# FFN block products over the prompt's 1024 tokens in 512 columns, and the 32 samples on column strips

## The chip, the core and the metric

The kernel runs on one core of one Trainium2 chip. The metric is the device time of one execution in microseconds (us). Its engines are TensorE (PE; weight loads PEld), VectorE (DVE), ScalarE (ACT), GpSimd (POOL) and SyncE (SP), which here only issues DMAs.

## The reference

One inference step of a one-layer decoder: a mixing layer (short convolution and gated delta rule), then an FFN with a squared ReLU, then a last RMSNorm, on one prompt of 1024 tokens (behind 16 meta tokens, dropped in the output) and on 8 running sequences of 4 new tokens, 32 "samples". Model width 1024, FFN width 4096, all fp32. The part that matters here:

```python
h = h + concat([y_a, y_b]) @ w_out
u = relu(rmsnorm(h, norm_ffn) @ w_up)      # 1024 -> 4096
h = h + (u * u) @ w_down                   # 4096 -> 1024
y_prompt, y_sample = rmsnorm(hp, norm_final)[:, N_META:], rmsnorm(hs, norm_final)
```

## The kernel before

Up to about 581 us the mixing layer runs; the change does not touch it. Then `hT` holds the residual stream feature-major: 8 tiles of 128 features by 1056 kept tokens, the 32 samples (`NS`) first, then the prompt.

An fp32 product is made as three products of the faster type fp32r: each operand is split into a high and a low part, and high x high, high x low and low x high are summed in PSUM. In the FFN this is combined with a Strassen-like scheme (Winograd's form): a product of 2 x 2 blocks takes 7 block products, `PRODUCTS`, of sums and differences of the blocks. Token halves are two of the block rows: `HALF` is 528 columns, half of the 1056 tokens, samples included. One block product, a *unit*, has four contraction tiles (two in down block 0) and three terms each. A PSUM bank holds 512 fp32 columns, so a unit writes its 528 columns as two `PART`s of 264 into the two banks of a pair: 24 matmuls (12 in block 0), which `product` (L2238) issues.

The up phase takes w_up in 16 pairs of column tiles (`UP_PAIRS`), c = 0 to 15: eight whole products for pair 0, 7 units for each of the others, called (c, x). For each unit ACT copies the weight block into `set_h` (`up_set_high`), POOL subtracts to get `set_l` (`up_low`), four sets ahead of TensorE at most; POOL also makes the sums S1 to S4 out of the raw weights (`up_sum`, `up_difference`, `up_less_own`, `up_rest`), S3 and S4 in place over raw blocks. DVE adds the units' banks into rows of u (`up_rows`), scales them by the inverse norm with the ReLU (`scale_row1`, `scale_row0`), ACT squares them, DVE makes the operand differences T (`turn_u12`, `turn_u34`), and SP sends them to memory and loads the next raw weights (`load_up`, 1 MB).

The down phase takes w_down in blocks of 2, 4, 4 and 4 pairs of contraction tiles (`BLOCKS`), 28 units each, called (b, x, pair); the operands come back from memory, ACT and DVE split them (`op_high`, `op_low`), and DVE adds each unit into `hT` (`down_rows`). The last two pairs go without the scheme: `last_down` makes 24 products (three token groups by eight feature tiles) of 4 x 3 matmuls of 384, 384 and 288 columns; between them finished token tiles are transposed (`turn_h`, 8 transposes each), squared on ACT, normed and sent. Three tiles stay for the end, in the order of `FIN`: two of the prompt and the samples' (32 rows). Their first halves are turned behind product 22, the rest behind product 23.

Each engine has its own instruction stream, in the order in which the code writes it; semaphores alone tie them. SP's DMAs wait in its stream too, so a load behind a send waits for what the send waits for.

In the mixing layer `sample_made`'s products (L2035) already use column strips: fp32 products with 32 columns of weights each, whose outputs are the partitions 32j to 32j + 31 of one bank. For each of 4 heads, 2 x 4 of them are written in the code; each fp32 matmul of the code leaves two records in the trace.

Of the kernel before, what the change touches and what calls it, by code (L numbers as in the profile page):

```python
# [13 lines left out]
P = 128  # L14
# [36 lines left out]
HALF, PART = KEPT // 2, KEPT // 4  # L51
# [14 lines left out]
U_SETS = [(0, i) for i in range(0, len(WHOLE), 2)] + U_SEQ[len(WHOLE):]  # L66
FIRST_BANKS = (0, 1, 0, 2, 3, 1, 3, 2, 0, 1, 0, 2, 3, 2, 1)
# [42 lines left out]
def build(nc, x_prompt, x_sample, state_conv_a, state_conv_qkv, state_ssm, meta_tokens, norm_mix, w_in,  # L110
# [4 lines left out]
    with ctx:  # L115
# [178 lines left out]
        ROW = KEPT * 4  # L294
# [4 lines left out]
        w_up_sum = [place(f"w_up_sum{i}", [P, 4, P], F32, a) for i, a in enumerate(s_at)]  # L299
        w_first_half = place("w_first_half", [P, 2, D], F32, RING)  # L300
# [8 lines left out]
        u_buf = [place(f"u_rows{i}", [P, 2, KEPT], F32, RK + 3 * OPB + 2 * ROW * i) for i in range(2)]  # L309
# [3 lines left out]


        u_h = place("u_last_high", [P, LT, KEPT], F32R, RK + 2 * OPB)
        u_l = place("u_last_low", [P, LT, KEPT], F32R, RK + 3 * OPB)
# [12 lines left out]
        FIN = [t for g in LAST_GROUPS for t in GTILES[g] if t] + [0]  # L329

        FIN_LAST = NT - 3
        FIN_TURN = {KT + 1: 0, KT + 3: 1, KT + 5: 2, 2 * KT + 1: 3, 2 * KT + 2: 4, 2 * KT + 4: 5}
        def halves_turned(r, half):

            return 2 * r + half + 1 if r < FIN_LAST else 2 * FIN_LAST + 3 * half + r - FIN_LAST + 1

# [51 lines left out]
        fin_y = sem("fin_y"); fin_y_act = sem("fin_y_act")  # L388
        out_sent = sem("out_sent"); s_out = sem("s_out"); dve_step = sem("dve_step")
# [36 lines left out]
        def unit_tables():  # L426
# [7 lines left out]
            banks = [(2 * i, 2 * i + 1) for i in pairs]  # L434
# [6 lines left out]

        def unit_pair(u):
            return ps_pair[UNIT_BANKS[u][0] // 2][:, :, 0:PART]
# [28 lines left out]
        def up_part(c, name):  # L472

            mi, kh = {"A11": (0, 0), "A12": (0, 1), "S4": (0, 1), "A21": (1, 0), "S3": (1, 0), "A22": (1, 1)}[name]
# [30 lines left out]
        for b in range(1, len(BLOCKS)):  # L505
            for i, name in enumerate(("S1", "S3", "S2", "S4")):
                for pair in range(PAIRS):
                    S_MADE[b, pair, name] = 4 * (UP_PAIRS - 1) + 4 * PAIRS * b + PAIRS * i + pair + 1

# [146 lines left out]
        def _(sp):  # L656
# [158 lines left out]
            def load_up(c):  # L815
                cols = slice(2 * P * c, 2 * P * c + 2 * P)
# [2517 lines left out]
```

## Time and profile before

| | |
|---|---|
| median of 3 runs | 1266.83 us (1266.21 to 1267.65) |
| the profiled execution | 1266.84 us, of it span 1265.0 us |
| granted TensorE clock, mean | 0.997 |
| busy: PE, DVE, POOL, ACT | 1244.9, 808.5, 654.7, 462.9 us |
| up phase | 581.3 to 916.2 us |
| down phase, blocks 0 to 3 | 916.2 to 1202.7 us |
| last products and their end | 1202.7 to 1265.0 us |

The span reaches from the first instruction to the last. PE's busy time counts a matmul from its start to a modelled end, and neighbours overlap, so start to start is the price of one. In the waits and the timeline, what stands behind an arrow is what ended an engine's idle time.

### The profile page before, as it was taken

Reading aid. Unit: us, or ns where it says so; the run is one execution under the profiler, and the core shown is the slowest. Engines: PE = TensorE matmul, PEld = TensorE weight load, DVE = VectorE, ACT = ScalarE, POOL = GpSimd, SP = SyncE. Lnnn points to the kernel's source line nnn. Section 1 sums busy time; section 2 is a strip of 40 time slices with the busy share of each in tenths; the row PEclk is TensorE's granted clock in tenths of the full one; section 3 lists DMA queues with packets and bytes.
Section 4 is the critical chain, followed back from the end, with each engine's and each line's share of the span. In section 5 each row is a group of like instructions: output and inputs, shape, how many; then the busy total and the mean of one; then the engine's idle time right before and its main releaser. Section 6 shows DMA issues by size and latency. Waiting matters only on the chain.

```text
span 1265.0 us, 23661 instructions
## 1 busy us (share of the span) xinstructions
PE 1244.9 (98%) x9592; PEld 1210.5 (96%) x9592; DVE 808.5 (64%) x1272; ACT 462.9 (37%) x794; POOL 654.7 (52%) x503
## 2 busy tenths in 40 slices
PE   7999999999999999999999999999999999999997
PEld 6999999899999999999999999999999999999997
DVE  6455898536564666646987666565667658566456
ACT  6565654321222213224232333333434433333303
POOL 2422120111121212214889898887889989788701
PEclk9999999999999999999999999999999999999999
DMA  6222673743323323231144344443745452542003
GB/s 203 55 72 75 173 208 76 214 121 92 93 68 97 96 60 94 85 101 35 41 169 165 144 140 151 145 155 127 257 141 205 170 167 72 204 137 70 18 18 121
DMA packets 164717, 152.86 MB, mean 121 GB/s; under 512 B 21095, under 2 KB 141315, under 8 KB 161922
## 3 DMA queue, kind: packets, MB, share of 16 engines
q1 hardware_dynamic: 141634, 138.49, 33.9%
q10 hardware_dynamic: 22976, 12.88, 3.7%
q8 instruction: 76, 1.25, 0.4%
q14 instruction: 31, 0.25, 0.1%
HBM read 104.05 MB, written 47.29 MB: 120 GB/s over the span
## 4 chain that ended last, share of the span: by engine, by line
PE 92%; DVE 3%; issue 2%; POOL 1%; DMA 1%; ACT 1%; SPq 0%; POOLq 0%; DVEq 0%; ACTq 0%
PE banks L2251 15%; PE banks L2254 15%; PE banks L2253 15%; PE banks L1712 11%; PE banks L1714 11%; PE banks L1713 11%; PE banks L2298 1%; PE banks L2299 1%; PE banks L2300 1%; PE banks L2182 1%; PE banks L1898 1%; DMA w_raw<-in_w_in 1%; DVE hT L3144 1%; PE banks L2306 1%; PE banks L1891 1%
## 5 line engine op out<-in xcount | busy, mean ns | idle before, releaser
L1712 PE MATMUL banks<-xn_high,w_high 128*128 128x384 f32 (+1 forms) x672 | 227.5, 339 | 0.9 <-DVE xn_low L2396 0.8
L1714 PE MATMUL banks<-xn_high,w_low 128*128 128x384 f32 (+1 forms) x672 | 219.2, 326 | 0.0
L1713 PE MATMUL banks<-xn_low,w_high 128*128 128x384 f32 (+1 forms) x672 | 219.1, 326 | 0.0
L959 POOL TENSOR_TENSOR w_low<-w_raw,w_high 128x1024 fp32r<-128x1024 f32 x30 | 76.6, 2552 | 231.1 <-ACT w_high L1226 231.1
L2251 PE MATMUL banks<-op_high,set_high 128*128 128x264 f32 x672 | 191.4, 285 | 0.2
L2254 PE MATMUL banks<-op_high,set_low 128*128 128x264 f32 x672 | 191.0, 284 | 0.0
L2253 PE MATMUL banks<-op_low,set_high 128*128 128x264 f32 x672 | 190.6, 284 | 0.0
L3144 DVE TENSOR_TENSOR hT<-hT,banks 128x528 f32<-128x528 f32 x148 | 100.7, 700 | 106.5 <-PE banks L2254 106.0
L1109 POOL TENSOR_TENSOR set_low<-w_up_raw,set_high 128x512 fp32r<-128x512 f32 x79 | 122.6, 1553 | 60.1 <-ACT set_high L1541 60.1
L2251 PE MATMUL banks<-up_high_T,set_high 128*128 128x264 f32 x496 | 141.7, 286 | 1.0 <-POOL up_low_T L1116 0.6
L2254 PE MATMUL banks<-up_high_T,set_low 128*128 128x264 f32 x496 | 141.0, 284 | 0.0
L2253 PE MATMUL banks<-up_low_T,set_high 128*128 128x264 f32 x496 | 140.7, 284 | 0.0
L1712 PEld LDWEIGHTS banks<-xn_high,w_high 128*128 128x128 f32 x672 | 127.4, 190 | 6.7 <-issue 3.6
L1713 PEld LDWEIGHTS banks<-xn_low,w_high 128*128 128x128 f32 x672 | 127.7, 190 | 0.0
L1714 PEld LDWEIGHTS banks<-xn_high,w_low 128*128 128x128 f32 x672 | 127.1, 189 | 0.0
L2251 PEld LDWEIGHTS banks<-op_high,set_high 128*128 128x128 f32 x672 | 126.4, 188 | 0.6 <-DVE op_low L3154 0.3
L2254 PEld LDWEIGHTS banks<-op_high,set_low 128*128 128x128 f32 x672 | 126.6, 188 | 0.0
L2253 PEld LDWEIGHTS banks<-op_low,set_high 128*128 128x128 f32 x672 | 126.5, 188 | 0.0
L2251 PE MATMUL banks<-up_high_B,set_high 128*128 128x264 f32 x408 | 116.6, 286 | 1.9 <-DVE u_rows L3053 1.6
L2254 PE MATMUL banks<-up_high_B,set_low 128*128 128x264 f32 x408 | 116.0, 284 | 0.0
L2253 PE MATMUL banks<-up_low_B,set_high 128*128 128x264 f32 x408 | 115.8, 284 | 0.0
L2251 PEld LDWEIGHTS banks<-up_high_T,set_high 128*128 128x128 f32 x496 | 93.3, 188 | 1.5 <-POOL up_low_T L1116 0.8
(394 smaller groups left out, 3048.6 us busy)
## 6 DMA issues: line engine op xcount, KB each, us to landing
op_raw<-ops_kept SPq DMA_DIRECT2D x21, 1056.0 KB, 4.9
w_up_raw<-in_w_up SPq DMA_DIRECT2D x16, 1024.0 KB, 5.6
ops_kept<-u_rows SPq DMA_DIRECT2D x28, 528.0 KB, 2.8
w_raw<-in_w_in SPq DMA_DIRECT2D x28, 512.0 KB, 4.2
ops_kept<-u_T SPq DMA_DIRECT2D x42, 264.0 KB, 2.1
w_down_half<-in_w_down SPq DMA_DIRECT2D x3, 2048.0 KB, 8.9
w_down<-in_w_down SPq DMA_DIRECT2D x24, 256.0 KB, 4.1
w_raw<-in_w_out SPq DMA_DIRECT2D x8, 512.0 KB, 4.1
```

Source lines behind the costliest of these rows:

```text
L959: pool.tensor_tensor(w_l[n % 2][:, :, :], w_raw[n % 2][:, :, :], w_h[n % 2][:, :, :].bitcast(F32), ALU.subtract).then_inc(w_low, 1)
L1109: pool.tensor_tensor(set_l[s % 4][:, :, :], up_source_at(s), set_h[s % 4][:, :, :].bitcast(F32), ALU.subtract).then_inc(w_low, 1)
L1712: pe.matmul(bank[:, 0:w], w_h[n % 2][:, k, :], hi[:, c0:c0 + w], start=(k == first), stop=False)
L1713: pe.matmul(bank[:, 0:w], w_h[n % 2][:, k, :], lo[:, c0:c0 + w], start=False, stop=False)
L1714: ins = pe.matmul(bank[:, 0:w], w_l[n % 2][:, k, :], hi[:, c0:c0 + w], start=False, stop=(k == last))
L1891: ins = pe.matmul(ps[5][0:c, c * h:c * h + c], kf[:, h, o:o + c], kf[:, h, o:o + c], start=True, stop=True)
L1898: ins = pe.matmul(ps[bank][0:c, c * h:c * h + c], kf[:, h, o:o + c], qf[:, h, o:o + c], start=True, stop=True)
L2182: ins = pe.transpose(ps[6 + m % 2][:, o:o + c], (xs0, xs)[f % 2][0:c, t, :], eye[0:c, 0:c])
L2251: pe.matmul(bank, high[:, j, :], op_high[:, j, cols], start=(j == 0 and not begun), stop=False, skip_group_check=True)
L2253: pe.matmul(bank, high[:, j, :], op_low[:, j, cols], start=False, stop=False, skip_group_check=True)
L2254: ins = pe.matmul(bank, low[:, j, :], op_high[:, j, cols], start=False, stop=(j == n - 1), skip_group_check=True)
L3144: dve.tensor_tensor(hc, hc, both, ALU.add if sign > 0 else ALU.subtract).then_inc(acc_read_dve, 1)
```

## The change

The units cover the prompt only: `HALF` is 512 columns, one matmul into one bank, 12 matmuls a unit (6 in block 0). `last_down` loses the 32 sample columns (its first group in `LAST_COLS` has 256 instead of 288). The samples go through the FFN apart, with raw fp32 weights:

- up: for every two pairs of w_up (`COUPLES`, 8) `sample_up(m)` makes 8 x 4 fp32 products, the samples' 32 columns of `xs_T` as the weights, 128 columns of raw w_up as the moving operand, strip j for the j-th column tile. ACT copies the 128 x 128 result (`sample_copy`), TensorE transposes it (`sample_turn`), DVE scales it with the ReLU (`sample_scale`), ACT squares it (`sample_square`).
- down: the groups `sample_down_half`, `sample_down_rest` (one of each for each block) and `sample_down_last` add all 32 tiles of u into one bank; at the end ACT keeps it, TensorE turns it back in two transposes, DVE adds it to `hT` (`sample_add`).
- as raw weights now have a second reader, S3 and S4 of the up phase get buffers of their own, and SP and POOL wait for the strips (`smp_strips`) before they overwrite raw weights.
- the samples' tile goes first in the last stage, behind product 3, so that two tiles stay for the end.

The order on each engine is written by hand. The diff, cut to its core:

```diff
-HALF, PART = KEPT // 2, KEPT // 4
+HALF, QUARTER = SEQ // 2, KEPT // 4
+COUPLES = UP_PAIRS // 2
-        FIN = [t for g in LAST_GROUPS for t in GTILES[g] if t] + [0]
-        FIN_LAST = NT - 3
-        FIN_TURN = {KT + 1: 0, KT + 3: 1, KT + 5: 2, 2 * KT + 1: 3, 2 * KT + 2: 4, 2 * KT + 4: 5}
+        LAST_COLS = [(NS, 2 * P), (NS + 2 * P, 3 * P), (NS + 5 * P, 3 * P)]
+        FIN = [0] + [t for g in LAST_GROUPS for t in GTILES[g] if t]
+        FIN_LAST = NT - 2
+        FIN_TURN = {3: 0, KT + 1: 1, KT + 3: 2, KT + 5: 3, 2 * KT + 1: 4, 2 * KT + 2: 5, 2 * KT + 4: 6}
-            banks = [(2 * i, 2 * i + 1) for i in pairs]
+            banks = [(2 * i,) for i in pairs]
         def up_source(c, name):
-            return w_up_sum[c % 2][:, :, :] if name in ("S1", "S2") else up_part(c, name)
+            if name == "S4" and c == 1:
+                return w_up_s4_first[:, :, :]
+            if name[0] == "S":
+                return w_up_sum[(c == 1) != (name == "S3")][:, :, :]
+            return up_part(c, name)
             def load_up(c):
+                if c >= 2:
+                    sp.wait_ge(smp_strips, strips_up((c - 2) // 2))
             def up_sum(c):
                 pool.wait_ge(w_load[c % 2], W_UP[c])
+                if c >= 2:
+                    pool.wait_ge(w_low, set_made(U_SET[c - 1, 6 if c > 2 else 2]))
             def down_difference(b, pair):
+                pool.wait_ge(smp_strips, strips_down(b, 0))
             def down_rest(b, pair):
+                pool.wait_ge(smp_strips, strips_down(b, 1))
+            def sample_copy(m):
+                act.wait_ge(smp_strips, strips_up(m))
+                act.activation(us_tok[m % 2][:, :], sample_part(m), ACT.Copy).then_inc(smp_act, 1)
-                for part in range(2):
-                    bank = ps[UNIT_BANKS[u][part]][:, 0:PART]
-                    cols = slice(PART * part, PART * part + PART)
-                    for j in range(n):
-                        pe.matmul(bank, high[:, j, :], op_high[:, j, cols], ...)
+                for j in range(n):
+                    pe.matmul(bank, high[:, j, :], op_high[:, j, :], ...)
...
+            def sample_up(m):
+                pe.wait_ge(w_load[0], W_UP[2 * m])
+                pe.wait_ge(w_load[1], W_UP[2 * m + 1])
+                for k in range(KT):
+                    for j in range(4):
+                        ins = pe.matmul(ps[1][QUAD * j:QUAD * j + QUAD, P * (m % 2):P * (m % 2) + P], xs_T[:, hrow(k), :],
+                                        w_up_raw[j // 2][:, k, P * (j % 2):P * (j % 2) + P], start=(k == 0), stop=(k == KT - 1))
+                ins.then_inc(smp_strips, 1)
+            def sample_turn(m):
+                pe.wait_ge(smp_act, copied(m))
+                pe.transpose(ps[3][:, P * (m % 2):P * (m % 2) + P], us_tok[m % 2][:, :], eye).then_inc(smp_turned, 1)
+            def sample_strips(cols, chunk, weights, first=False, last=False):
+                for j in range(4):
+                    ins = pe.matmul(ps[5][QUAD * j:QUAD * j + QUAD, cols], sample_u(chunk), weights(strip_pair(j)), ...)
+            def sample_down_half(b):
+                pe.wait_ge(w_load[0], HALF_LOADED[b])
+                for k in range(n):
+                    ins = sample_strips(slice(0, 2 * P), 2 * (k0 + k), lambda pair: half[:, k, 2 * P * pair:2 * P * pair + 2 * P], ...)
+            def sample_down_rest(b):
+                pe.wait_ge(w_load[1], A12_LOADED[b])
+                for k in range(n):
+                    for mi in range(2):
+                        ins = sample_strips(slice(P * mi, P * mi + P), 2 * (k0 + k) + 1, lambda pair: parts[mi][:, k, pair, :])
             for i in range(len(WHOLE)):
                 up_whole(i)
+                if i == 2:
+                    sample_up(0)
+                if i == 6:
+                    sample_turn(0)
             for c, x in U_SEQ[len(WHOLE):]:
                 up(c, x)
+                if c % 2 == 0 and x == 1:
+                    sample_up(c // 2)
+                if c % 2 == 0 and x == 3:
+                    sample_turn(c // 2)
+                if (c, x) == (UP_PAIRS - 1, 3):
+                    sample_down_half(0)
             for b, x, pair in D_SEQ:
                 down(b, x, pair)
+                if (b, x, pair) == (0, 0, 0):
+                    sample_down_rest(0)
+                if (b, x, pair) == (0, NP - 1, PAIRS - 1):
+                    sample_down_half(1)
+                if b and (x, pair) == (1, 0):
+                    sample_down_rest(b)
+                if 1 <= b < len(BLOCKS) - 1 and (x, pair) == (NP - 1, 1):
+                    sample_down_half(b + 1)
+                if b == len(BLOCKS) - 1 and (x, pair) == (2, 0):
+                    sample_down_last()
+                if b == len(BLOCKS) - 1 and (x, pair) == (3, 3):
+                    sample_turn_back()
```

## Rows read from the trace of the kernel before

**Rows 1.** The page: engines' busy time; the chain that ended last, by engine.

```profile
PE 1244.9 (98%) x9592; PEld 1210.5 (96%) x9592; DVE 808.5 (64%) x1272; ACT 462.9 (37%) x794; POOL 654.7 (52%) x503
PE 92%; DVE 3%; issue 2%; POOL 1%; DMA 1%; ACT 1%; SPq 0%; POOLq 0%; DVEq 0%; ACTq 0%
```

**Rows 2.** Busy us by stretch: length, PE, PEld, DVE, ACT, POOL; clock, DMA, GB/s.

```profile
581.30:642.30 61.00, 58.20 (x464) 56.75 (x463) 51.41 (x52) 24.44 (x37) 46.98 (x32) 1.00 0.18 62
642.30:916.20 273.90, 273.89 (x2256) 273.90 (x2257) 178.18 (x189) 94.02 (x129) 234.57 (x150) 1.00 0.47 161
957.30:1202.70 245.40, 245.19 (x2018) 244.81 (x2017) 154.24 (x166) 97.55 (x111) 215.55 (x134) 1.00 0.36 125
609.20:642.60 33.40, 30.60 (x245) 29.79 (x244) 28.52 (x24) 8.70 (x13) 33.40 (x23) 1.00 0.23 83
```

**Rows 3.** Timeline of PE, up phase: start, duration, engine, line, operation, tiles, shape.

```profile
651.12 0.28 PE L2251 MATMUL banks<-up_high_B,set_high 128*128 128x264 f32 x1
...
895.84 0.28 PE L2251 MATMUL banks<-up_high_B,set_high 128*128 128x264 f32 x1
```

**Rows 4.** Timeline of PE: ends of two runs of 384 columns.

```profile
45.82 0.34 PE L1712 MATMUL banks<-xn_high,w_high 128*128 128x384 f32 x1
...
54.01 0.34 PE L1714 MATMUL banks<-xn_high,w_low 128*128 128x384 f32 x1
...
1202.74 0.34 PE L2298 MATMUL banks<-u_last_high,w_last_high 128*128 128x384 f32 x1
...
1221.70 0.34 PE L2298 MATMUL banks<-u_last_high,w_last_high 128*128 128x384 f32 x1
```

**Rows 5.** Timeline of PE around a group of column strips.

```profile
205.86 0.34 PE L1714 MATMUL banks<-xn_high,w_low 128*128 128x384 f32 x1
206.13 1.96 PE L2035 MATMUL banks<-S_sample,wq_sample 128*32 128x128 f32 x64
...
208.30 0.34 PE L1713 MATMUL banks<-xn_low,w_high 128*128 128x384 f32 x1
```

**Rows 6.** That line's records: count, min/median/max ns, first and last start.

```profile
L2035 PE MATMUL banks<-S_sample,wq_sample x64: 272/273/298, 206.1 to 207.8; 128*32 128x128 f32 x64
```

**Rows 7.** Timeline of PE around eight transposes, last stage.

```profile
1248.66 0.29 PE L2300 MATMUL banks<-u_last_high,w_last_low 128*128 128x288 f32 x1
1248.79 1.04 PE L2306 MATMUL banks<-c_main,hT 128*128 128x128 f32 x8
...
1249.80 0.29 PE L2299 MATMUL banks<-u_last_low,w_last_high 128*128 128x288 f32 x1
```

**Rows 8.** Waits, 975 to 995 us: waiter, releaser: us in total, times, longest.

```profile
PEld banks L2251 <- DVE op_low L3154: 0.3, 1, 0.3
```

**Rows 9.** Timeline of PE, first product of unit (2, 4), idle time before it.

```profile
642.31 0.36 PE L2251 MATMUL banks<-up_high_B,set_high 128*128 128x264 f32 x1 [1.56 <-DVE u_rows L3053]
```

**Rows 10.** Timeline, pair 4: ACT's square behind set 5; last matmul of unit (4, 3).

```profile
678.90 1.09 ACT L1593 ACTIVATE u_rows<-u_rows 128x1056 f32<-128x1056 f32 x1 [0.66 <-DVE u_rows L3110]
...
683.05 0.28 PE L2254 MATMUL banks<-up_high_T,set_low 128*128 128x264 f32 x1
```

**Rows 11.** Timeline of SP's queue, loads of w_first_12.

```profile
906.89 1.82 SPq L867 DMA_DIRECT2D w_first<-in_w_down  x2
```

**Rows 12.** DMA issues: what, queue, operation, count, KB each, median us to landing.

```profile
out<-y_tok SPq DMA_DIRECT2D x8, 512.0 KB, 2.6
...
w_first<-in_w_down SPq DMA_DIRECT2D x4, 256.0 KB, 4.6
...
out<-y_tok SPq DMA_DIRECT2D x1, 128.0 KB, 2.1
```

**Rows 13.** Timeline of the end, behind the last product.

```profile
1257.06 0.60 ACT L1679 ACTIVATE y_squares<-banks 128x512 f32<-128x512 f32 x1 [1.74 <-PE banks L2306]
...
1258.82 1.15 ACT L1697 ACTIVATE y_tok<-y_tok,rx 128x1024 f32<-128x1024 f32 x1
...
1262.32 0.34 SPq L930 DMA_DIRECT2D out<-y_tok  x1
```

More of the change, by code:

```diff
@@ L308, in build @@
         assert 2 * OPB + 32768 <= 16 * SLOT and s_at[1] + 2048 <= R1
-        u_buf = [place(f"u_rows{i}", [P, 2, KEPT], F32, RK + 3 * OPB + 2 * ROW * i) for i in range(2)]
+        u_buf = [place(f"u_rows{i}", [P, 2, SEQ], F32, RK + 3 * OPB + 2 * ROW * i) for i in range(2)]
         assert 3 * OPB + 4 * ROW <= 16 * SLOT
@@ L2256, in product @@
-                ins.then_inc(acc_done, 1)
+                n, bank = high.shape[1], unit_bank(u)
+                for j in range(n):
+                    pe.matmul(bank, high[:, j, :], op_high[:, j, :], start=(j == 0 and not begun), stop=False,
+                              skip_group_check=True)
+                    pe.matmul(bank, high[:, j, :], op_low[:, j, :], start=False, stop=False, skip_group_check=True)
+                    ins = pe.matmul(bank, low[:, j, :], op_high[:, j, :], start=False, stop=(j == n - 1),
+                                    skip_group_check=True)
@@ new lines, in sample_turn @@
+            def sample_turn(m):
+                pe.wait_ge(smp_act, copied(m))
+                if m >= 2:
+                    pe.wait_ge(smp_dve, scaled(m - 2))
+                pe.transpose(ps[3][:, P * (m % 2):P * (m % 2) + P], us_tok[m % 2][:, :], eye).then_inc(smp_turned, 1)
+            def sample_strips(cols, chunk, weights, first=False, last=False):
+                for j in range(4):
+                    ins = pe.matmul(ps[5][QUAD * j:QUAD * j + QUAD, cols], sample_u(chunk), weights(strip_pair(j)),
+                                    start=first, stop=last, skip_group_check=True)
+                return ins
@@ new lines, in sample_down_half @@
+            def sample_down_half(b):
+                k0, n = BLOCKS[b]
+                pe.wait_ge(w_load[0], HALF_LOADED[b])
+                pe.wait_ge(smp_act, squared((2 * (k0 + n) - 1) // 4))
+                half = w_down_half if b else w_first_half
+                for k in range(n):
+                    ins = sample_strips(slice(0, 2 * P), 2 * (k0 + k), lambda pair: half[:, k, 2 * P * pair:2 * P * pair + 2 * P],
+                                        first=(b == 0 and k == 0))
+                ins.then_inc(smp_strips, 1)
@@ L2258, in up_whole, with sample_turn_back @@
+            def sample_turn_back():
+                pe.wait_ge(smp_act, squared(COUPLES - 1) + 1)
+                for half in range(2):
+                    ins = pe.transpose(ps[7][:, P * half:P * half + P], down_tok[:, half, :], eye)
+                ins.then_inc(smp_turned, 1)
             def up_whole(i):
@@ L3085, in whole_rows @@
                 u, row = U_UNIT[0, i], i // 4
-                both, right = unit_pair(u), split(u_half(0, row, 1))
+                both, right = unit_bank(u), u_half(0, row, 1)
                 dve.wait_ge(acc_done, done(u))
@@ L3090, in whole_rows @@
                 elif i % 4 == 2:
-                    ins = dve.tensor_copy(split(u_half(0, row, 0)), both)
+                    ins = dve.tensor_copy(u_half(0, row, 0), both)
                 else:
@@ L3254, in _ @@
                         last_u_low(2 * (x - 4) + pair - 2)
+                    if b == len(BLOCKS) - 1 and (x, pair) == (4, 0):
+                        sample_add()
             def last_rows(q):
```

172 lines of the change are left out of this document (127 added, 45 removed).

## The prediction

> **What bounds the kernel now.** I read the head of the page first: TensorE is busy 98% of the span, and the chain that ended last lies on it for 92% [rows 1]. So a microsecond taken from or given to TensorE counts, unless it is in a stretch where TensorE waits. Next the busy time by stage. From 581.3 (first up product) to 642.3 us TensorE lacks 2.8 us of 61.0, and from 609.2 to 642.6 POOL has not one idle moment: that stretch runs at POOL's pace. After it TensorE has next to none (0.01 us up to 916.2, where the down products begin, 0.2 us from 957.3, their block 1, to 1202.7, where the last products begin), and POOL has room (234.6 of 273.9 us, 215.6 of 245.4) [rows 2]. So the sum is made from 642.3 us on, on TensorE's queue; what lies before is judged by POOL.
>
> **The gap between products.** A matmul's own duration overlaps its neighbours, so the price is start to start. At 264 columns: from the first product of pair 3 (651.12) to the first of pair 15 (895.84) lie 12 x 7 units of 24, 2016 matmuls: 244.72 / 2016 = 121.4 ns [rows 3]. At 384: 8.19 us over 47 gaps in a dense run = 174.3 ns, and 18.96 us over 108 in the last products, unit ends included, = 175.6 ns [rows 4]. From 121.4 to 174.3 the slope is 0.441 ns a column. A 512-column product is not in this trace; continued by 128 columns the line gives 230.7 from the dense run, 232.0 from the last products. I take 231.1, near the dense run because both ends of that line are long undisturbed runs; the lower bound is the slope of 2.4 GHz alone, 0.417 ns: 174.3 + 53.3 = 227.6. A pair of 264s becomes one 512: 2 x 121.4 - 231.1 = 11.7 ns saved.
>
> **Saved on TensorE after 642.3.** Pairs of matmuls left there: 3 + 13 x 7 = 94 up units of 12, 28 down units of block 0 of 6, 84 later down units of 12, together 1128 + 168 + 1008 = 2304. 2304 x 11.7 ns = 27.0 us. The last products lose 32 columns in 96 matmuls: 96 x 32 x 0.441 = 1.4 us. Sum -28.4.
>
> **The strips.** The trace has this very form once: 32 fp32 products in the code, 64 records, 32 columns of weights, 128 moving columns, strips in turn. Last dense start ahead 205.86, the second one behind it 208.30: 2.44 us, where two plain gaps would be 0.35. So a group of that size adds 2.09 us [rows 5]. The 64 records are busy for 1.96 us and one lasts 0.27 [rows 6], so first to last start is 1.69 us, 26.8 ns a record, half of the 53.3 ns that one pass of 128 columns takes at 2.4 GHz: the strips run side by side. 64 x 26.8 ns = 1.71 us, and entering and leaving costs the other 0.38. The Trainium skill (TensorEngine Tiling (Array Packing), Key Properties) warns that a change of tiling mode drains the engine; the row agrees that switching has a price. Without one the sum below would be 15 x 0.38 = 5.7 us smaller. Each sample_up (32 products of 128), each half or rest of a four-part block (the same column count) and sample_down_last is one such group, 2.09 us; block 0's half and rest hold half of it, 0.85 + 0.38 = 1.23. After 642.3 there are six sample_up, three half, three rest, one last: 13 x 2.09 = 27.2, and 2 x 1.23 = 2.5.
>
> **Transposes.** Eight in a row shift the next product by 1249.80 - 1248.66 - 2 x 0.133 = 0.87 us, 0.109 each, with no fixed part [rows 7]. Six sample_turn and two back: 0.9 us. The sample tile's eight move from the end into the stream, and the halves taken early fall from 12 to 8: +4 x 0.109 = 0.4. Sum of what is added: 31.0 us. TensorE's queue after 642.3: +2.6.
>
> **Stalls that go.** TensorE's weight loads lack 0.6 us in the stage of blocks 1 to 3 [rows 2], half of it a wait for DVE's op_low in block 1 [rows 8]; I put all of it down to that. A half group before block 1 and a rest group inside it give DVE 2.09 us each: -0.6.
>
> **The first stage.** TensorE saves 19 units x 12 x 11.7 ns = 2.7 us and gets two sample_up and two transposes, 4.4. In its own order it would come 1.7 us later to the product of 642.31, for which it waits 1.56 us on u_rows today [rows 9], of 2.8 us in the stage [rows 2]. That cover takes it, if POOL and DVE keep their times. They may not quite: sample_up(0) stands ahead of five whole products, whose evictions DVE interleaves with the raw operands that ACT and then POOL need. I count +0.3, between -0.3 (528 elements become 512 on all of them) and +1.5 (the whole shift reaches POOL). If the cover were gone, it would be +1.7.
>
> **Waits that are added.** sample_turn(m) holds TensorE's queue until ACT has copied. In pair 4 ACT's work ahead of that copy ends at 678.90 + 1.09 = 679.99, and the product behind which the transpose stands begins its last matmul at 683.05, to which the strips add 2.09 [rows 10]: some 5 us of room; nothing. sample_down_rest(0) needs w_first_12, issued at 906.89 [rows 11], 4.6 us to landing [rows 12], so there by 911.5; its turn comes behind the first block-0 product, after 916.2: nothing. SP's load_up(2) waits for sample_up(0), the third whole product instead of an earlier set, with load_up(3) and row sends behind it; these and its data are wanted only once pair 1 is done, twelve products on. POOL's new waits are for its own earlier output, and it has 39 us of room in that stage. DVE's small sample operations lie beside products with room on DVE.
>
> **The end.** Today three tiles end: second-half squares on ACT from 1257.06, ACT's scaling at 1258.82 and once more for the third tile, last output issued at 1262.32 [rows 13]. With two tiles TensorE has 8 transposes after the last product instead of 12, so the squares begin about 0.33 us earlier; one square and the third tile's scaling go. The scalings end near 1259.6 (ACT) and 1260.2 (DVE) on the old scale; the last output is then 512 KB, 2.6 us to landing [rows 12], an estimated 2.9 as two follow each other, against 2.1 for 128 KB: 2.1 - 0.8 = 1.3 us saved (bounds 0.5 and 2).
>
> **Sum.** +2.6 - 0.6 + 0.3 - 1.3 = +1.0 us. The profiled execution took 1266.84 (span 1265.0, 1.84 around it), the median is 1266.83: 1267.8. A measurement of this kernel can tell about 0.2%, 2.5 us, from no change.
>
> **Rivals.** *A: the width costs less.* If what is beyond 2.4 GHz is a fixed price per matmul, 512 columns take 227.6 ns: 2304 x 3.5 = 8.1 us less, 1259.7. Against it: 264 and 384 differ by 0.441 a column, not 0.417, in runs of thousands. The Trainium skill (TensorE: Matmul & The Clock Gate, Back-to-back issue gap) has N/2.4 + 2.5 ns, such a fixed price, which would be 112.5 at 264; the row has 121.4, so the trace speaks against it. Chance of ending over 0.2% faster 0.15, nearly all from here; it decides below 229.6 ns.
> *B: the width costs more.* By the line through the last products, 232.0: +2.1, 1269.9; at 233 +4.4, 1272.2. Slower by 0.2% begins at 231.8. Speaks for it: product units have ends, and halving the matmuls leaves as many. 0.13.
> *C: strip groups cost more here.* The row's group stands between dense runs. If the fixed part doubled where a product waiting for its set follows, 15 x 0.38 = 5.7 us: 1273.5; slower from 0.1 us a group. For it: one row for 17 groups. Against: in the code that row's group waits for semaphores as well, so an entry of that kind is in its 0.38. 0.12.
> *D: an added wait is real*, most likely POOL late in the first stage, with the cover gone: +1.4 to +5. 0.06.
> *E: the strips don't run side by side when eight steps accumulate in one place:* 15 groups would last up to four times as long, 13 x 5.1 + 2 x 2.6 us more, 1339. Against: the row's group accumulates too, in twos. 0.02.
> The rest, 0.52, stays within 0.2%. Faster 0.15, slower 0.13 + 0.12 + 0.06 + 0.02 = 0.33. Range 1262.5 to 1272.5: half of A's distance, and B with part of C.
>
> **What would show it.** 512-column products 231 ns apart; 64 strip records in 1.7 us with 0.38 us around them; the (2,4) product still starting near 642; no wait before the sample transposes; no 0.3 us gaps in block 1; the last output issued about 2 us sooner behind the last product. I am wrong if a gap over 0.1 us stands at each group, or if the width is off by 1 ns, which alone is 2.3 us.

## The result and the profile after

The changed kernel takes 1257.3 us (median of 4 runs, 1256.4 to 1259.1) against 1266.6 us beside it: a ratio of 0.9929, 95% interval [0.9916, 0.9942]. I had forecast 1267.8, no measurable change, in a range from 1262.5 to 1272.5: 10.5 us too high and outside the range. The profiled execution took 1257.46 us, span 1255.7.

The head of the page and the chain by engine, which answer to [rows 1]:

```profile
span 1255.7 us, 20503 instructions
...
PE 1237.1 (99%) x7950; PEld 1090.9 (87%) x7950; DVE 801.7 (64%) x1283; ACT 462.4 (37%) x810; POOL 646.7 (52%) x503
...
PE 95%; DVE 2%; POOL 1%; issue 1%; DMA 1%; ACT 1%; SPq 0%; POOLq 0%; DVEq 0%; ACTq 0%
```

TensorE is the bound as before. The weight loads fell from 96% to 87%: in the units there are half as many for the same columns. Now the same stages, cut at the same pieces of work: first up product, unit (2, 4), block 0, block 1, last products (length, then PE, PEld, DVE, ACT, POOL busy, clock, DMA, GB/s), against [rows 2]:

```profile
580.25:641.47 61.22, 59.02 (x365) 46.97 (x365) 51.03 (x55) 24.90 (x40) 46.89 (x32) 1.00 0.19 61
641.47:912.03 270.56, 270.56 (x1537) 222.20 (x1536) 178.87 (x196) 95.78 (x142) 230.29 (x150) 1.00 0.48 159
912.03:953.29 41.26, 41.26 (x233) 33.01 (x231) 25.99 (x34) 16.08 (x31) 35.30 (x43) 1.00 0.53 184
953.29:1194.73 241.44, 241.44 (x1302) 196.92 (x1299) 147.68 (x166) 94.97 (x111) 210.41 (x132) 1.00 0.36 122
```

From the cuts of both traces, worked out from the starts of the first or last matmul of each stage:

| stage | before | after | change | forecast |
|---|---|---|---|---|
| up to the first up product | 581.32 | 580.25 | -1.07 | 0 (not touched) |
| to unit (2, 4) | 60.99 | 61.22 | +0.23 | +0.3 |
| to the first last product | 560.43 | 553.26 | -7.17 | +3.0 |
| last products, to the last matmul | 52.89 | 51.74 | -1.15 | -1.0 |
| last matmul to the end | 9.41 | 9.21 | -0.20 | -1.3 |

Nearly all of the miss stands in the third row, where TensorE has no idle time and the sum was one of durations. (The forecasts of that row and the next are the terms of the prediction sorted by place: -27.0, +29.7, +0.9, -0.6 above; -1.4, +0.4 below.) So which duration was wrong? First the strips, against [rows 5]: TensorE around one `sample_up`, start, duration.

```profile
674.01 0.39 PE L2331 MATMUL banks<-up_high_T,set_low 128*128 128x512 f32 x1
674.33 1.96 PE L2345 MATMUL banks<-w_up_raw,h_sample 128*32 128x128 f32 x64
676.21 0.50 PE L2328 MATMUL banks<-up_high_T,set_high 128*128 128x512 f32 x1
676.55 0.40 PE L2330 MATMUL banks<-up_low_T,set_high 128*128 128x512 f32 x1
```

From the last product ahead to the second one behind: 676.55 - 674.01 = 2.54 us, less two product gaps of 0.227: 2.09 us, the number of the prediction. All eight `sample_up` add 2.085 us, block 0's two groups 1.21 each (forecast 1.23), the other down groups 2.07 to 2.09. The strips run side by side and no wait stands ahead of them or of the sample transposes. So the strips were right, and the wide products are left, against [rows 3]: the first products of pairs 5 and 6, 84 matmuls apart and without a strip group between.

```profile
690.09 0.39 PE L2328 MATMUL banks<-up_high_B,set_high 128*128 128x512 f32 x1
...
709.12 0.39 PE L2328 MATMUL banks<-up_high_B,set_high 128*128 128x512 f32 x1
```

19.03 us / 84 = 226.5 ns; over the 2469 gaps between two such matmuls that no wait and no other work lengthens the mean is 227.0, where I had 231.1. 2304 x 4.1 = 9.4 us: that is the miss.

### The profile page after: what moved, and what is told of

The parts are those of the page before. It is cut to its first block, busy times and chain, and to the rows that moved or that the text cites. A ratio compares the mean times of both kernels' runs of the same rounds, so it can differ in the third digit from the quotient of the medians.

```text
span 1255.7 us, 20503 instructions
## 1 busy us (share of the span) xinstructions
PE 1237.1 (99%) x7950; PEld 1090.9 (87%) x7950; DVE 801.7 (64%) x1283; ACT 462.4 (37%) x810; POOL 646.7 (52%) x503
## 4 chain that ended last, share of the span: by engine, by line
PE 95%; DVE 2%; POOL 1%; issue 1%; DMA 1%; ACT 1%; SPq 0%; POOLq 0%; DVEq 0%; ACTq 0%
PE banks L2328 15%; PE banks L2330 15%; PE banks L2331 15%; PE banks L1792 11%; PE banks L1794 11%; PE banks L1793 11%; PE banks L2359 1%; PE banks L2345 1%; PE banks L2441 1%; PE banks L2442 1%; PE banks L2443 1%; PE banks L2262 1%; PE banks L1978 1%; DMA w_raw<-in_w_in 1%; PE banks L1971 1%
## 5 line engine op out<-in xcount | busy, mean ns | idle before, releaser
L1792 PE MATMUL banks<-xn_high,w_high 128*128 128x384 f32 (+1 forms) x672 | 227.2, 338 | 1.0 <-DVE xn_low L2565 0.9
L3333 DVE TENSOR_TENSOR hT<-hT,banks 128x512 f32<-128x512 f32 x148 | 98.3, 684 | 109.2 <-PE banks L2331 108.4
L2328 PE MATMUL banks<-op_high,set_high 128*128 128x512 f32 x336 | 131.6, 392 | 0.0
L2330 PE MATMUL banks<-op_low,set_high 128*128 128x512 f32 x336 | 130.8, 389 | 0.0
L2331 PE MATMUL banks<-op_high,set_low 128*128 128x512 f32 x336 | 130.7, 389 | 0.0
L1158 POOL TENSOR_TENSOR set_low<-w_up_sum,set_high 128x512 fp32r<-128x512 f32 x59 | 97.4, 1656 | 28.2 <-ACT set_high L1595 28.2
L2328 PE MATMUL banks<-up_high_T,set_high 128*128 128x512 f32 x248 | 97.8, 395 | 1.8 <-POOL up_low_T L1165 1.4
L2330 PE MATMUL banks<-up_low_T,set_high 128*128 128x512 f32 x248 | 96.6, 390 | 0.0
L2331 PE MATMUL banks<-up_high_T,set_low 128*128 128x512 f32 x248 | 96.5, 389 | 0.0
L2328 PE MATMUL banks<-up_high_B,set_high 128*128 128x512 f32 x204 | 80.8, 396 | 0.4 <-POOL set_low L1158 0.4
L2330 PE MATMUL banks<-up_low_B,set_high 128*128 128x512 f32 x204 | 79.5, 390 | 0.0
L1233 POOL TENSOR_TENSOR set_low<-w_down,set_high 128x512 fp32r<-128x512 f32 x36 | 67.2, 1873 | 16.8 <-ACT set_high L1704 16.7
```

The source lines that it names most:

```text
L1158: pool.tensor_tensor(set_l[s % 4][:, :, :], up_source_at(s), set_h[s % 4][:, :, :].bitcast(F32), ALU.subtract).then_inc(w_low, 1)
L1233: pool.tensor_tensor(down_set(b, set_l, s), down_source(b, pair, PRODUCTS[x][0]), down_set(b, set_h, s).bitcast(F32), ALU.subtract).then_i ...
L1792: pe.matmul(bank[:, 0:w], w_h[n % 2][:, k, :], hi[:, c0:c0 + w], start=(k == first), stop=False)
L2328: pe.matmul(bank, high[:, j, :], op_high[:, j, :], start=(j == 0 and not begun), stop=False, skip_group_check=True)
L2330: pe.matmul(bank, high[:, j, :], op_low[:, j, :], start=False, stop=False, skip_group_check=True)
L2331: ins = pe.matmul(bank, low[:, j, :], op_high[:, j, :], start=False, stop=(j == n - 1), skip_group_check=True)
```

## Experiments

Two theories at the start. *L*: the price per column of the prediction's line is right (0.441 ns), and 512 is cheap for a reason of its own. *F*: a matmul takes its columns at 2.4 GHz and a price of its own on top that no longer grows from 384 columns on.

### One width after another

Added at the end of TensorE's stream; the results are not used.

```diff
+for w in (64, 96, 128, 160, 192, 224, 256, 264, ..., 496, 512):
+    for n in range(16):
+        pair, k = n % PAIRS, n // PAIRS % LT
+        pe.matmul(ps[0][:, 0:w], wx_h[pair][:, k, 0:P], u_h[:, k, 0:w], ...)
+        pe.matmul(ps[0][:, 0:w], wx_h[pair][:, k, 0:P], u_l[:, k, 0:w], ...)
+        pe.matmul(ps[0][:, 0:w], wx_l[pair][:, k, 0:P], u_h[:, k, 0:w], ...)
```

> The changed kernel with 864 more fp32r matmuls at the end of TensorE's stream, which nothing reads: 48 at each of 18 widths from 64 to 512 columns, same operand tiles, same 128 x 128 weights' form, first column always the same. It shows the price of a matmul, start to start, against its width in one dense run. Known so far: 121.4 ns at 264, 174.3 at 384 (kernel before), 227.0 at 512 (kernel after). Theory L (a straight line, with something that makes 512 alone cheap): 0.441 ns a column from 264 on up to the last width below 512, so 416: 188.4, 448: 202.5, 480: 216.6, 496: 223.7, and then 227.0 at 512, only 3.3 more for 16 columns. Theory F (2.4 GHz a column and a price per matmul on top that has levelled off by 384, near 14 ns): 416: 187.3, 448: 200.6, 480: 214.0, 496: 220.6, 512: 227.3. Below 264 both expect the price per matmul to fall further: 11.3 at 256 already seen (118.0), at 128 no more than 10 (63). The two differ by 2.6 ns at 480 and 3.1 at 496. If the run shows 231 at 512, the cheap gap comes from the units' own tiles and not from the width (theory T). The whole takes about 130 us longer than the changed kernel, near 1390 us.

Measured, mean of 47 gaps, and what is left beyond the columns at 2.4 GHz:

| columns | 256 | 264 | 288 | 304 | 320 | 352 | 384 | 416 | 448 | 480 | 496 | 512 |
|---|---|---|---|---|---|---|---|---|---|---|---|---|
| ns | 119.8 | 120.1 | 131.6 | 137.9 | 146.6 | 160.0 | 173.4 | 188.3 | 206.6 | 216.8 | 223.5 | 227.3 |
| beyond | 13.1 | 10.1 | 11.6 | 11.2 | 13.3 | 13.3 | 13.4 | 14.9 | 19.9 | 16.8 | 16.8 | 13.9 |

How to read one off the timeline: the first matmul of the 384 group and the first of the 416 group behind it, 48 gaps, 8.33 us / 48 = 173.5 ns.

```profile
1335.75 0.34 PE L2531 MATMUL banks<-u_last_high,w_last_high 128*128 128x384 f32 x1
...
1344.08 0.35 PE L2531 MATMUL banks<-u_last_high,w_last_high 128*128 128x416 f32 x1
```

Neither theory holds. 256, 320, 352, 384 and 512 columns share 13.1 to 13.9 ns, as F says; 416 to 496 lie above it, three of them on L's line; 264 to 304 lie below, and 264 costs no more than 256. Theory T (the units' tiles) is out: 512 is cheap here as well. Neither a line nor one price on top gives these rows; whether the width alone makes them, this run does not say.

### The widening taken back

Each product in two matmuls of 256 columns into one bank. The second start falls into a bank that may already hold a sum, so this kernel computes other sums for the prompt; it is there for its time.

```diff
-for j in range(n):
-    pe.matmul(bank, high[:, j, :], op_high[:, j, :], ...)
+for part in range(2):
+    cols = slice(256 * part, 256 * part + 256)
+    bank = both[:, cols]
+    for j in range(n):
+        pe.matmul(bank, high[:, j, :], op_high[:, j, cols], ...)
```

> The changed kernel with each 512-column matmul of a block product cut into two of 256 columns into the same bank, first half of the columns first (24 matmuls a unit again; strips and all else as changed). It undoes the widening alone, less the 8 sample columns of each part. If the width's price is what moved the result (theory F, and L with a cheap 512): a pair of 256 costs 2 x 118.0 = 236.0 against 227.0, 9.0 ns for each of 2304 pairs after the first stage's end, +20.7 us, so 1278 us (1276 to 1281). If the gain over my forecast came from elsewhere and a 512 costs 231 as forecast: 2 x 118.0 - 231.1 = 4.9 ns, +11.3 us, 1268.6. If part of the price belonged to a change of the weights, which stay in order here too, nothing changes in these numbers.

Measured: 1287.7 us, 1.0182 [1.0165, 1.0198] of the kernel before; 1287.7 less 0.9929 of the 1265.6 beside it is 31 us more than the change. I had taken 118.0 for 256 columns from few and mixed gaps of the last products; here are 168 of them:

```profile
695.99 0.28 PE L2331 MATMUL banks<-up_high_B,set_high 128*128 128x256 f32 x1
...
716.15 0.28 PE L2331 MATMUL banks<-up_high_B,set_high 128*128 128x256 f32 x1
```

20.16 us / 168 = 120.0. A pair costs 240.0 against 227.0, 13.0 x 2304 = 30.0 us, and 29.8 is what the stages behind unit (2, 4) are longer. My number for this run failed, its reading stands: the width's worth is a full price of 13 ns for each matmul that goes, and more than this kernel's strips cost.

### The strips left out

No sample products, transposes, copies, squares or scalings, and none of the waits for them.

```diff
-sample_up(c // 2)
+pass
-sp.wait_ge(smp_strips, strips_up((c - 2) // 2))
+pass
```

and so for each of the 35 such calls and waits.

> The changed kernel without the samples' way through the FFN: no column strips, no sample transposes, copies, squares, scalings, and none of the waits for them, so the samples' rows leave without the FFN's part. It prices the added part by itself. My sum of strips and transposes: after the first stage 13 x 2.09 + 2 x 1.23 + about 0.9 of transposes = 30.6 us; with the durations of the changed kernel's trace 13 x 2.085 + 1.21 + 1.21 + 0.9 = 30.4. If TensorE's queue stays the bound, the time falls by that: 1257.3 - 30.4 = 1226.9 us. If a strip group costs more than its own gap (late sets, drained queues, rival C of the prediction): it falls by more than 31.5. If POOL or DVE takes over as the bound (the groups no longer give them 2 us each to catch up; a wait of 0.3 to 0.6 us of block 1 returns, and POOL's sets come late in the up phase): it falls by less, 25 to 29.5 us, and TensorE shows waits for set_low, op_low or down_rows that the changed kernel has not.

Measured: 1228.1 us, 0.9705 [0.9688, 0.9721]; against the changed kernel's 0.9929 that is 28.4 us (2.24% of 1265.6). The sum of 30.4 us was for the stages behind unit (2, 4) alone: by the starts in both traces these are 27.6 us shorter, 2.8 less than the sum, and the first stage is 1.8 us shorter by itself. The missing part shows in TensorE's waits, first product of three units in block 1, idle time in brackets:

```profile
948.28 0.50 PE L2328 MATMUL banks<-op_high,set_high 128*128 128x512 f32 x1 [0.59 <-POOL set_low L1233]
...
951.76 0.50 PE L2328 MATMUL banks<-op_high,set_high 128*128 128x512 f32 x1 [0.47 <-POOL set_low L1233]
...
955.24 0.50 PE L2328 MATMUL banks<-op_high,set_high 128*128 128x512 f32 x1 [0.46 <-POOL set_low L1233]
```

Blocks 1 to 3 are 9.60 us shorter where the groups there made 12.65 (6 x 2.07 and two transposes): start to start, four such places lose 2.7 us (for the fourth, 0.5 us, the profile names no engine). Of the three forecasts the third holds: the groups gave POOL time in block 1. The prediction's 0.6 us for stalls that go is of the same kind and in the same block, but its wait was for DVE's op_low [rows 8], not for POOL. Rival C, dearer groups, is out.

### Places

From here on the question is what makes 448 dear and 512 cheap. The same added products, 24 for each of 18 widths with the first column at 0, then three widths at other first columns:

```diff
+places = [(w, 0) for w in (256, 260, 264, ..., 504, 512)]
+places += [(w, at) for w in (264, 448, 512) for at in (8, 264, 512)]
+for w, at in places:
+    cols = slice(at, at + w)
```

> The changed kernel with 648 more fp32r matmuls at the end of TensorE's stream, which nothing reads: 24 for each of 18 widths from 256 to 512 with the first column 0, then widths 264, 448 and 512 with the first column at 8, 264 and 512. In the first run of this kind 256, 320, 352, 384 and 512 columns all took their columns at 2.4 GHz plus 13.3 to 13.9 ns, but 264 only 10.1 and 448 19.9 more. Theory W: what a matmul costs beyond its columns follows its width alone; it is 13.3 ns at widths that are multiples of 32 apart from 448, drops step by step from 13.3 at 256 to 10 at 264 and is back at 13.3 a little further on, and the same at every place: 264 takes 120.0 (120 to 121.5), 448 206.6, 512 227 at first column 0, 8, 264 and 512. Theory P: it follows where the columns lie in the tile: with another first column 264 and 448 move by 3 ns or more (264 to 123.3, 448 to 200.0, what 13.3 on top gives) while 512 stays. Either way 512 stays within 226 to 229, so that the cheap gap of the changed kernel is no luck of a place. Near 1360 us in all.

| first column | 0 | 8 | 264 | 512 |
|---|---|---|---|---|
| 264 columns, ns | 121.4 | 122.4 | 122.4 | 120.0 |
| 448 columns, ns | 202.7 | 200.0 | 200.0 | 202.6 |
| 512 columns, ns | 227.2 | 233.3 | 233.3 | 227.8 |

Theory W is out. P is right that the place counts, though 264 moves by 1.0 ns and 448 by 2.7 where it asked for 3 or more, and wrong in the one thing I was sure of: 512 does not stay. Eight columns further on the same matmul takes 6.1 ns more, and then it lies above my 231.1.

### Where 512 columns may start

```diff
+places = [(512, at) for at in (0, 2, 4, 8, 12, 16, 24, 32, 48, 64, 96, 128, 192, 256, 384, 512)]
+places += [(384, at) for at in (0, 4, 8, 12, 16, 32, 64, 128, 256)]
```

> The changed kernel with 600 more fp32r matmuls at the end of TensorE's stream, which nothing reads: 24 of 512 columns with the first column at each of 16 places from 0 to 512, then 24 of 384 columns at each of 9. Known: 512 columns take 227.2 at 0, 227.8 at 512, 233.3 at 8 and at 264; 384 take 173.3 at 0. Theory P64: a start that is a multiple of 16 columns (64 bytes) is as good as 0, the others cost 6 ns more: 227 at 0, 16, 32, 48, 64, 96, 128, 192, 256, 384, 512 and 233 at 2, 4, 8, 12, 24. Theory P128 or coarser: 16, 48 (and 32, 96 if coarser) cost 233 too. Theory 8: only 8 and what is like it modulo 256 is dear, all others 227. If any start gives less than 226.7, a kernel could still gain from it. For 384 no theory has a number from a row at another start; at 13.3 to 20 ns on top it is 173 to 180. Near 1365 us in all.

Two groups of 24 in the timeline: first column 8 (from 1265.70), first column 128 (from 1310.25), each to the first matmul of the next group.

```profile
1265.70 0.40 PE L2533 MATMUL banks<-u_last_high,w_last_high 128*128 128x512 f32 x1
...
1271.30 0.39 PE L2533 MATMUL banks<-u_last_high,w_last_high 128*128 128x512 f32 x1
...
1310.25 0.39 PE L2533 MATMUL banks<-u_last_high,w_last_high 128*128 128x512 f32 x1
...
1315.70 0.39 PE L2533 MATMUL banks<-u_last_high,w_last_high 128*128 128x512 f32 x1
```

5.60 / 24 = 233.3 and 5.45 / 24 = 227.1. Over all starts (mean of 20 gaps): 226.6 to 228.2 at 0, 64, 128, 192, 256, 384 and 512; 228.8 at 16; 231.7 to 233.8 at 2, 4, 8, 12, 24, 32, 48 and 96. P64 as I wrote it is wrong (32, 48 and 96 are dear) and 8 is not alone; the coarse form fits, in steps of 64 columns or 256 bytes from the tile's first column, with 16 as an exception that I can't explain. No start is below 226.6. At 384 columns the start moves little: 173.0 to 176.0.

A step of 256 bytes is not the same as a multiple of 256 bytes. By the offsets in the code this tile begins at byte 117888 of its partition, which is 128 past a multiple of 256, and so do the operands of the units (16512 and on). The start 32 columns further is a true multiple by that count, and it is dear (233.3). The weights of these matmuls lie 128 bytes past a multiple too; whether the moving operand's own address decides, or its place against the weights that are loaded meanwhile, no run takes apart.

### The operands of the kernel moved

The same question in the kernel itself: all operands of the block products 32 bytes lower, with the buffers that share their room, nothing else changed; then, as a control, 256 bytes lower.

```diff
-UOP_AT = {"B11": R1, "T1": R1 + OPB, ...
+R1s, RKs = R1 - 32, RK - 32
+UOP_AT = {"B11": R1s, "T1": R1s + OPB, ...
```

> The changed kernel with one thing moved: the operands of all block products (and the buffers that share their room, those of the last products too) lie 32 bytes, 8 columns, lower in the local memory; same work, same order. In the run on places 512 columns took 227.2 ns a matmul with the first column at 0 and 227.8 at 512, but 233.3 at 8 and at 264. Theory P (the place of the operand decides; the changed kernel's operands happen to lie well, which a price by width alone can't know): the units' gap rises from 227.0 to 233.3, 2304 x 6.3 = 14.5 us on TensorE's queue, 1257.2 + 14.5 = 1271.7 us (1268 to 1274 with the last products, whose 384 and 256 columns move by up to 3 ns each), so slower than the kernel before. Theory W (only the width counts in the kernel; what the run on places shows comes from its own narrow pattern of two rows of one tile): nothing changes, 1256 to 1259 us.

Measured: 1275.5 us, 1.0083 [1.0051, 1.0115] of the kernel before. The first products of units (5, 0) and (6, 1), 96 matmuls apart:

```profile
695.04 0.40 PE L2329 MATMUL banks<-up_high_B,set_high 128*128 128x512 f32 x1
...
717.44 0.40 PE L2329 MATMUL banks<-up_high_T,set_high 128*128 128x512 f32 x1
```

22.40 / 96 = 233.3 ns, as in the run on places. Behind unit (2, 4) the stages are 14.54 us longer, 2304 x 6.3. Of the time above 1271.7, the profiled execution (1276.15) shows 5.3 us in the first stage, in a wait of TensorE; the DVE operations ahead of it, and TensorE's product:

```profile
622.90 8.50 DVE L3293 SCALAR_TENSOR_TENSOR u_rows<-u_rows,h_squares 128x1024 f32<-128x1024 f32 x1
...
631.92 1.21 DVE L3300 SCALAR_TENSOR_TENSOR u_rows<-u_rows,h_squares 128x1024 f32<-128x1024 f32 x1
...
632.14 0.77 PE L2329 MATMUL banks<-up_high_T,set_high 128*128 128x512 f32 x1 [3.39 <-DVE u_rows L3264]
```

and the stretch behind that wait (the columns of the stages above):

```profile
632.20:637.20 5.00, 5.00 (x12) 3.72 (x12) 4.34 (x5) 2.39 (x4) 4.11 (x3) 0.50 0.45 171
```

One scaling of DVE lasts 8.50 us, in the changed kernel 2.42; TensorE idles 3.39 us for it and then gets half its clock (0.50 in the last line, 1.2 GHz) for 5 us. The runs of this kernel spread from 1271.9 to 1284.1, its lowest at the forecast. Whether the move brought that wait, or a different meeting of DVE and POOL did, I did not test.

> The same move as in the shifted run, by 256 bytes (64 columns) instead of 32. In the run on starts, 512 columns took 226.6 to 228.2 ns wherever the first column was a multiple of 64, and 231.7 to 233.8 at all others but 16 (228.8). If the place in steps of 64 columns is what decides: the units' gap stays 227.0 and the time that of the changed kernel, 1256 to 1259 us, 0.993 of the kernel before. If the move as such is what cost the shifted run its time (other neighbours of the operands, the room that is shared): some 1272 to 1276 us again.

Measured: 1258.9 us, 0.9939 [0.9918, 0.9960]. Two products of the up phase, 42 matmuls apart:

```profile
649.83 0.39 PE L2329 MATMUL banks<-up_high_B,set_high 128*128 128x512 f32 x1
...
659.35 0.39 PE L2329 MATMUL banks<-up_high_B,set_high 128*128 128x512 f32 x1
```

9.52 / 42 = 226.7 ns; over all such gaps it is 227.0, and each stage from the first up product to the last matmul lies within 0.03 us of the changed kernel's. So not the move, but 32 bytes out of step make 512 columns dear.

### The end, and the groups put together

One move on DVE: the last product's rows ahead of two operations that don't hurry.

```diff
+last_rows(3 * KT - 1)
 (the first halves of the two last tiles' weighing)
-last_rows(3 * KT - 1)
```

> The changed kernel with one move on DVE: the last rows of the last product ahead of the first halves of the two last tiles' squares, which today stand before them and keep TensorE waiting 0.44 us for its last two transposes. If that order is why the end after the last matmul's start took 9.21 us instead of the 8.1 of my forecast: the last rows are ready about 0.9 us sooner (two DVE operations of 0.6 us less what they overlap), TensorE's wait goes, squares, scalings and the last output follow 0.5 to 0.9 us earlier, 8.3 to 8.7 us behind the last matmul. If the squares that now come later are what the scaling waits for: no change (9.0 to 9.4). Total 1256.4 to 1257.3 us; a difference this small shows in the profile's tail, not in the ratio.

The changed kernel's end on TensorE and DVE:

```profile
1246.18 1.28 DVE L3475 TENSOR_TENSOR y_tok<-banks,norm_final_b 128x512 f32<-128x512 f32 x2
...
1247.38 0.41 DVE L3461 TENSOR_TENSOR hT<-hT,banks 128x256 f32<-128x256 f32 x1
...
1247.85 0.44 PE L2449 MATMUL banks<-c_main,hT 128*128 128x128 f32 x2 [0.44 <-DVE hT L3461]
...
1250.84 0.75 DVE L3485 TENSOR_SCALAR y_tok<-y_tok,rx 128x1024 f32<-128x1024 f32 x1
```

and that of the kernel with the move:

```profile
1246.45 1.11 PE L2449 MATMUL banks<-c_main,hT 128*128 128x128 f32 x8
...
1250.12 0.75 DVE L3485 TENSOR_SCALAR y_tok<-y_tok,rx 128x1024 f32<-128x1024 f32 x1
```

The wait is gone, all eight transposes run in one piece, and the end comes 8.63 us behind the last matmul's start instead of 9.21. The ratio, 0.9925 [0.9913, 0.9938], can't show 0.6 us, as I expected.

```diff
-if (b, x, pair) == (0, NP - 1, PAIRS - 1): sample_down_half(1)
-if b and (x, pair) == (1, 0): sample_down_rest(b)
-if 1 <= b < len(BLOCKS) - 1 and (x, pair) == (NP - 1, 1): sample_down_half(b + 1)
-if b == len(BLOCKS) - 1 and (x, pair) == (2, 0): sample_down_last()
+if b and (x, pair) == (0, 0):
+    sample_down_half(b)
+    sample_down_rest(b)
+    if b == len(BLOCKS) - 1: sample_down_last()
```

> The order of the tail run, and the column-strip groups of the down phase's blocks 1 to 3 put together: half and rest of a block behind its first product (block 3 with the last group too), so that 3 visits to the column strips take the place of 7; same work. The strips' fixed part was 0.38 us a group in the trace of before. If it is paid per visit: 4 x 0.38 = 1.5 us less, with the tail 2.0 to 2.4 us less than the changed kernel, 1255.0 us. If the groups' places matter more, because block 1's first products lean on the 2 us that two of them gave POOL and DVE just before (without any groups TensorE waits some 2.7 us for set_low there): the gain shrinks to 0 to 1 us, with waits of 0.3 to 0.7 us for set_low at the start of block 1. If a merged group of 4.1 us makes SP's loads or POOL late: waits over 1 us in blocks 2 and 3 and a time above the changed kernel's.

This run keeps the move at the end. Block 0 and blocks 1 to 3 of it as stretches, and its group in block 1 on TensorE's timeline:

```profile
912.14:951.45 39.31, 39.31 (x202) 32.27 (x200) 25.29 (x33) 14.14 (x31) 33.31 (x41) 1.00 0.51 175
951.45:1193.41 241.96, 241.96 (x1332) 198.33 (x1330) 148.20 (x167) 96.81 (x112) 215.91 (x134) 1.00 0.37 125
```

```profile
954.26 1.93 PE L2359 MATMUL banks<-w_down_half,u_sample 128*32 128x256 f32 x32
956.01 1.93 PE L2359 MATMUL banks<-w_down,u_sample 128*32 128x128 f32 x64
957.87 0.50 PE L2328 MATMUL banks<-op_high,set_high 128*128 128x512 f32 x1
```

The two stretches lose 1.43 us together (41.26 + 241.44 before that), 0.36 for each visit less, and PE stays busy all through. With the end: 1255.55 us, 0.9913 [0.9899, 0.9928], the fastest of the kernels that do all the work; its five runs (1254.02 to 1255.85) lie just below the five of the changed kernel on the same chip (1255.87 to 1258.63). That kernel, once more:

> The changed kernel once more, unchanged, beside the others on the same chip: 0.993 of the kernel before (0.9916 to 0.9942), and the base against which the tail run and the merged run are read.

1257.2 us, 0.9930 [0.9917, 0.9943].

## Why the prediction was wrong, step by step

- **What bounds the kernel: right.** TensorE's queue from unit (2, 4) on, POOL's pace ahead of it. The first stage took its two groups for 0.23 us (forecast 0.3): the 1.56 us wait on `u_rows` is gone, as the prediction had it, and TensorE waits for POOL instead, 1.4 us for `up_low_T` and 0.8 for `set_low` (0.6 each before). The sum is a balance: without the groups that stage takes 59.41 us, 1.6 less than before, so of their 4.4 us the groups cost 1.8 there.
- **The gap of a 512-column product: wrong, and it is the miss.** The prediction said that the line from 264 to 384 columns runs on to 231.1 ns. The units took 227.0: 2304 x 4.1 = 9.4 of the 10.5 us. Both feet of the line were well measured; what was wrong is that the line through them runs on to 512. 264 columns cost 120.0 to 122.4 ns, hardly more than 256 (119.6 to 120.0), so the lower foot stood some 2 ns below what 13.3 ns on top would give (123.3), and the slope came out too steep. The upper foot, 174.3, stood 1 ns above the 173.3 to 173.4 of 384 columns at a good start, and that counts twice, in the foot and in the slope. Each foot brought some 2 of the 4.1 ns. And no width has one price: 512 columns take 226.6 to 228.2 or 231.7 to 233.8 ns by where they start, my 231.1 between the two. The change put every operand at a good start, and that was luck: the tiles begin where they did before, and a row of 512 columns is 2048 bytes. 32 bytes lower it is slower than the kernel before (1.0083). A saving of 27.0 us was thus 2304 x (242.8 - 227.0) = 36.4, and would have been 21.9 on the bad starts.
- **The trace of before had a hint.** Its 264-column gaps, in units of 24, are not all alike: by the starts in the trace, behind the second term at the first step of the first part they average 115.6 ns, behind the same term at the second step of the second part 126.7 (197 units each). Same work, another place in the tile: I took the mean and did not ask.
- **Rival A: its number right, its chance too low.** It had 227.6 ns and 1259.7 us, and I gave it 0.15 because 264 and 384 differ by 0.441 a column. ("In runs of thousands" held for 264; the rows of 384 were 47 and 108 gaps.) The Trainium skill (TensorE: Matmul & The Clock Gate, Back-to-back issue gap) gives, for the gap of a single matmul at full clock, columns at 2.4 GHz plus a fixed 2.5 ns. At five widths the rows agree with that form, not with its figure: 13.1 to 13.9 ns at 256, 320, 352, 384 and 512 columns; but at the same start 264 to 304 have 10.1 to 11.6 and 416 to 496 have 14.9 to 19.9, so no one price holds for all widths, and that 512 lies on it is in part luck for A. The halved products show 13.0 ns for each matmul more. I had thrown out the form because the figure did not fit.
- **The strips: right.** 2.085 us a group against 2.09, block 0's 1.21 against 1.23, side by side. The kernel with merged groups bears out the fixed part: 0.36 us for a visit, 0.38 forecast. Without them the stages behind unit (2, 4) are 27.6 us shorter and not 30.4, since the groups also hide POOL's lateness in block 1. Rivals C and E are out, and so is D: the first stage grew by 0.23 us, and behind unit (2, 4) TensorE has no wait.
- **The stalls that go: right in kind.** No 0.3 us gaps in block 1; without the groups waits come back there, 2.7 us, now for POOL instead of DVE.
- **The end: wrong by 1.1 us** (forecast -1.3, measured -0.2). 0.6 of it is an order on DVE that I did not look at: the first halves of the last two tiles are weighed ahead of the last rows, TensorE waits 0.44 us, and the run with the move gives 0.6 back. There the scaling ends 4.5 us behind the last matmul's start, as forecast. The rest is the last transfer: from the end of DVE's scaling (1251.59) to the end of the span 4.1 us, where I estimated some 3.5 with the issue. No run takes that apart.
- **-1.07 us in the mixing layer** is no part of the change: in the same kernel's next profile that stage took 579.03 instead of 580.25.
- **The range** allowed half of A's distance. One nanosecond of that gap is 2.3 us, as the prediction says itself; an extrapolation by 128 columns was not known to 2 ns, and the range should have held A whole.

## What to carry to other kernels

Price a matmul of a width that the trace does not show by rows whose operand lies as the new one will, or give the range both prices; a line through two widths is not enough when the count is in the thousands. Fewer, wider products are worth the price per matmul that goes (here 13 ns), but see where the wide operand's rows start: here the good starts were 256 bytes apart, 32 bytes off took the whole gain away, and which of the places is good only a run told. Put work that needs another tiling of the array together, 0.36 us a visit, and where a slower engine is just behind, put it there.

## What was not expected of the hardware

- The start of the moving operand: 512 columns in 226.6 to 228.2 ns at multiples of 64 columns from the tile's first one, 231.7 to 233.8 at nearly all other starts tried, in 24 matmuls as in 2304. For 448 columns it is the other way round (200.0 at 8 and 264, 202.7 at 0). Two runs of 448 columns at the same start gave 206.6 and 202.7 with another sequence of operand rows, so the start isn't all. What lies behind it stays open.
- Narrow fp32r matmuls gain nothing: 111.7 ns at 64 columns and 111.9 at 224, at a granted clock of 0.98 and 1.00.
- The clock fell without idle time. Behind 48 matmuls of 64 columns, back to back, the granted clock of the run on widths went to 0.50 (1.2 GHz) while TensorE was busy; its last idle time, 0.45 us, lay 5.5 us back. It stayed there through the 96, 128 and 160 columns (213.7 to 213.9 ns each) and into the 192:

```profile
1246.00:1252.00 6.00, 5.74 (x51) 5.74 (x52) 2.69 (x8) 2.42 (x5) 1.10 (x2) 0.98 0.41 165
1252.00:1262.00 10.00, 10.00 (x49) 10.00 (x48) 0.00 (x0) 0.00 (x0) 0.00 (x0) 0.50 0.10 39
...
1293.00:1303.00 10.00, 10.00 (x88) 10.00 (x87) 0.00 (x0) 0.00 (x0) 0.00 (x0) 1.00 0.00 0
```

- One DVE scaling took 8.50, 2.42 or 1.21 us (the moved kernel, the changed kernel, and the next operation of that shape in the moved one). Beside the first, POOL ran six operations of 1.3 us without a pause (622.79 to 630.31), beside the second POOL's own took up to 2.3, beside the third POOL stood still. The Trainium skill (SBUF — State Buffer, SBUF: two separate sides) says that DVE and GpSimd share a pair of ports of which the first taker keeps the other out for a whole instruction. The rows look as if the loser can lose it several times over; no run shows that this is the cause.
